# A hybrid encoder layer on eight cores: VectorE's sum of the next gates moved ahead of the output combination, and the sample's last four weight slabs kept out of the tiles' slab buffers

## The diff under test

On VectorE `mix(k)` moves from before the feed-forward piece `ffn(k, 11)` to after the sum `gates_z(k + 1)`. The sample's slabs 12 to 15 get other buffers: before, slab q lay in buffer q mod 6, so 12 and 13 in the two `fs` buffers, 14 in `h2T[1]` and 15 in `uT`; now 12 to 15 lie in buffers 2 to 5 (`h2T[1]` and the three in `uT`), each after slab q - 4. The `fs` buffers are thus free for the tiles after the sample's slabs 6 and 7. The load of slab q from 12 on therefore waits for the use and the store of slab q - 4 instead of q - 6, GpSimd issues the stores in a matching order, and all waits on these semaphores are adapted.

```diff
--- before.py
+++ after.py
@@ -169,8 +169,11 @@
         FS = [("ups", s) for s in range(8)] + [("dns", s) for s in range(8)]
         slot_s = [fs[0][:, :, :], fs[1][:, :, :], h2T[1][:, :, :]] + [uT[:, 8 * i:8 * i + 8, :] for i in range(3)]
 
+        hs = lambda q: q % 6 if q < 12 else q - 10
+        hn = lambda q: 16 * (q // 6 + 1) if q < 12 else 48
+
         def slab_s(q):
-            return slot_s[q % 6]
+            return slot_s[hs(q)]
 
         def used_s(q):
             return ("p_us", q + 1) if q < 8 else ("p_ds", q - 7)
@@ -463,7 +466,7 @@
                     elif kind == "ups":
                         if s == 0:
                             e.wait_ge(S("d_h2s"), 1)
-                        e.wait_ge(S("ld_sl%d" % (s % 6)), 16 * (s // 6 + 1))
+                        e.wait_ge(S("ld_sl%d" % hs(s)), hn(s))
                         pb = fring(("ups", s), "a_us", s + 1)
                         for m in range(4):
                             for kc in range(KC):
@@ -487,7 +490,7 @@
                         if s == 0:
                             e.wait_ge(S("d_us"), 8)
                         q = 8 + s
-                        e.wait_ge(S("ld_sl%d" % (q % 6)), 16 * (q // 6 + 1))
+                        e.wait_ge(S("ld_sl%d" % hs(q)), hn(q))
                         pb = fring(("dns", s), "d_ys", s + 1)
                         w = slab_s(q).rearrange("p a b -> p (a b)").rearrange("p (j n) -> p j n", n=128)
                         for j in range(32):
@@ -807,8 +810,8 @@
                             e.wait_ge(S("kv_outs"), 32)
                             e.wait_ge(S("p_ds"), 8)
                             e.wait_ge(S("st_sl3"), 48)
-                            e.wait_ge(S("st_sl4"), 32)
-                            e.wait_ge(S("st_sl5"), 32)
+                            e.wait_ge(S("st_sl4"), 48)
+                            e.wait_ge(S("st_sl5"), 48)
                         act(uT[:, s, :], bank(place[("up", u, s)]), AF.Relu, "a_re")
                     elif kind == "ups":
                         e.wait_ge(S("p_us"), s + 1)
@@ -1216,7 +1219,7 @@
                     return
                 tl, b = divmod(k - 1, 4)
                 if b == 0 and tl == 1:
-                    e.wait_ge(S("p_ds"), 7)
+                    e.wait_ge(S("p_ds"), 5)
                     e.wait_ge(S("st_sl2"), 48)
                 if b == 0 and tl >= 2:
                     e.wait_ge(S("p_up"), 32 * (tl - 1))
@@ -1386,7 +1389,6 @@
                 ffn(k, 10)
                 if main:
                     pm(k, 3)
-                    mix(k)
                 ffn(k, 11)
                 if k == 0:
                     e.wait_ge(S("d_mod"), 10)
@@ -1398,6 +1400,8 @@
                         ts(wout[:, h, :], wout[:, h, :], gmo[:, h:h + 1], ALU.mult, "d_wout" if h == 3 else None)
                 if k < NBLK:
                     gates_z(k + 1)
+                if main:
+                    mix(k)
                 if k + 2 <= NBLK:
                     hg(k + 2)
                 if k < NBLK:
@@ -1449,12 +1453,12 @@
 
             def load_sl(q):
                 src = wup_d[q] if q < 8 else wdn_d[q - 8].rearrange("p j n -> p (j n)").rearrange("p (a b) -> p a b", b=512)
-                e.dma_start(out=slab_s(q), in_=src).then_inc(S("ld_sl%d" % (q % 6)), 16)
+                e.dma_start(out=slab_s(q), in_=src).then_inc(S("ld_sl%d" % hs(q)), 16)
 
             def store_sl(q):
                 dst = wup_s[q] if q < 8 else wdn_s[q - 8].rearrange("p j n -> p (j n)").rearrange("p (a b) -> p a b", b=512)
-                e.wait_ge(S("ld_sl%d" % (q % 6)), 16 * (q // 6 + 1))
-                e.dma_start(out=dst, in_=slab_s(q)).then_inc(S("st_sl%d" % (q % 6)), 16)
+                e.wait_ge(S("ld_sl%d" % hs(q)), hn(q))
+                e.dma_start(out=dst, in_=slab_s(q)).then_inc(S("st_sl%d" % hs(q)), 16)
 
             e.wait_ge(S("p_mod"), 12)
             for q in range(3):
@@ -1477,13 +1481,18 @@
             e.wait_ge(S("d_nv"), 1)
             e.dma_start(out=ons_d, in_=nvec[:]).then_inc(S("st_outs"), 16)
             for q in range(6, 16):
-                nm, v = used_s(q - 6)
+                p = q - 6 if q < 12 else q - 4
+                nm, v = used_s(p)
                 e.wait_ge(S(nm), v)
-                e.wait_ge(S("st_sl%d" % (q % 6)), 16 * (q // 6))
+                e.wait_ge(S("st_sl%d" % hs(p)), hn(p))
                 load_sl(q)
-                if q >= 9:
+                if 9 <= q < 12:
                     store_sl(q - 3)
-            for q in range(13, 16):
+                if q == 11:
+                    store_sl(9)
+                if q >= 12:
+                    store_sl(q - 2)
+            for q in range(14, 16):
                 store_sl(q)
 
             for u in range(NMT):
@@ -1534,10 +1543,10 @@
             def load_slab(q):
                 u, i = divmod(q, 16)
                 if u == 0:
-                    e.wait_ge(S("st_sl%d" % (i % 6)), 16 * (i // 6 + 1))
+                    e.wait_ge(S("st_sl%d" % hs(i)), hn(i))
                 if q < 2:
-                    e.wait_ge(S("p_ds"), 5 + q)
-                    e.wait_ge(S("st_sl%d" % q), 48)
+                    e.wait_ge(S("p_us"), 7 + q)
+                    e.wait_ge(S("st_sl%d" % q), 32)
                 else:
                     nm, v = slab_free(q - 2)
                     e.wait_ge(S(nm), v)
```

## What the kernel has to compute

```python
h = rmsnorm(x, g_norm1) * (1 + sc1) + sh1
z = h @ w_in                                  # mLSTM q, k, v, o, gates i and f; attention q, k, v
h_m, attn, state = mixers(...)                # chunkwise mLSTM with gates, banded attention
h_m = rmsnorm(h_m, g_mlstm_out) * sigmoid(mo)
x = x + ga1 * (concat([h_m, attn]) @ w_out)
h2 = rmsnorm(x, g_norm2) * (1 + sc2) + sh2
u = square(relu(h2 @ w_up))                   # 1024 -> 4096
x = x + ga2 * (u @ w_down)                    # 4096 -> 1024
```

## Where the time went without the edit

| | before |
|---|---|
| median of 3 runs | 1857.59 us (1853.85 to 1859.99) |
| the profiled execution, own time | 1861.02 us |
| its span on the slowest core | 1859.2 us (cores 1853.3 to 1859.3) |
| TensorE matmul busy | 1710.2 us, 92% |
| VectorE busy | 972.1 us, 52% |
| ScalarE busy | 817.0 us, 44% |
| GpSimd busy | 79.0 us, 4% |
| granted TensorE clock by core | 0.966 to 0.972 |
| chain that ended last: TensorE, DMA, VectorE, ScalarE | 78%, 7%, 5%, 5% |

### Profiler output for the unedited kernel

One profiled execution on the slowest core, in us unless ns is written; L12 is line 12 of the kernel. 1 busy time (PEld: TensorE's weight loads), 2 busy tenths in 40 slices (PEclk: granted clock), 3 DMA queues, 4 the chain that ended last, 5 costly groups with the idle time before them and its releaser, 6 DMA issues.

```text
span 1859.2 us, 38583 instructions; the slowest of 8 cores (1853.3 to 1859.3 us)
## 1 busy us (share of the span) xinstructions
PE 1710.2 (92%) x13649; PEld 984.4 (53%) x13649; DVE 972.1 (52%) x2637; ACT 817.0 (44%) x1532; POOL 79.0 (4%) x144
## 2 busy tenths in 40 slices
PE   1498977887999999999999999999999999999997
PEld 0245545665555555555555555555555555555443
DVE  1567656665555555555555555565556555543210
ACT  1677534543553355335533553355335533542210
POOL 1000011010000000000000000000000000000000
PEclk9989986878999999999999999999999999999999
DMA  9997567697223432342234223422342234224543
GB/s 202 217 217 175 136 111 205 127 213 206 103 103 126 169 107 103 125 170 104 103 125 170 103 103 126 171 103 103 126 170 103 103 125 159 92 92 142 174 158 123
DMA packets 44360, 260.08 MB, mean 140 GB/s; under 512 B 5136, under 2 KB 9136, under 8 KB 18960
## 3 DMA queue, kind: packets, MB, share of 16 engines
q1 hardware_dynamic: 25872, 172.79, 27.3%
q0 software_dynamic: 18304, 84.83, 19.7%
HBM read 260.99 MB, written 34.48 MB: 159 GB/s over the span
## 4 chain that ended last, share of the span: by engine, by line
PE 78%; DMA 7%; DVE 5%; ACT 5%; issue 4%; DVEq 0%; POOL 0%; ACTq 0%; SPq 0%; POOLq 0%
PE psp L461 22%; PE psp L483 22%; PE psp L235 13%; PE psp L317 6%; PE psp L445 6%; DMA wdn_s<-sb_fs 2%; DMA wdn_s<-sb_uT 2%; ACT sb_uT L612 1%; DMA sb_h2T<-w_ada 1%; DMA sb_fs<-wup_s 1%; PE psp L413 1%; ACT sb_sq L612 1%; PE psp L435 1%; ACT sb_PmA L612 1%; PE psp L425 1%
## 5 line engine op out<-in xcount | busy, mean ns | idle before, releaser
L461 PE MATMUL psp<-sb_h2T,sb_fs 128*128 128x512 bf16 x2048 | 476.8, 380 | 4.2 <-DMA sb_fs<-wup_s 4.1
L483 PE MATMUL psp<-sb_uT,sb_fs 128*128 128x512 bf16 x2048 | 473.5, 379 | 0.0
L461 PEld LDWEIGHTS psp<-sb_h2T,sb_fs 128*128 128x128 bf16 x2048 | 193.0, 98 | 205.4 <-issue 6.9
L483 PEld LDWEIGHTS psp<-sb_uT,sb_fs 128*128 128x128 bf16 x2048 | 193.3, 98 | 201.2
L612 ACT ACTIVATE sb_uT<-psp 128x512 bf16<-128x512 f32 x288 | 171.9, 597 | 245.4 <-PE psp L461 236.9
L942 DVE SCALAR_TENSOR_TENSOR sb_xr<-psp,sb_modT,sb_xr 128x128 f32<-128x128 f32 (+1 forms) x320 | 120.0, 425 | 275.9 <-PE psp L445 149.4
L235 PE MATMUL psp<-sb_win,sb_hT 128*128 128x512 bf16 (+3 forms) x1056 | 237.5, 371 | 0.6 <-DVE sb_vf L947 0.4
L932 DVE TENSOR_TENSOR sb_uT<-sb_uT 128x512 bf16<-128x512 bf16 x256 | 108.4, 423 | 214.2 <-ACT sb_uT L612 213.8
L235 PEld LDWEIGHTS psp<-sb_win,sb_hT 128*128 128x128 bf16 (+1 forms) x1056 | 105.7, 102 | 108.2 <-issue 12.8
L612 ACT ACTIVATE sb_sq<-sb_xr 128x1024 f32<-128x1024 f32 x48 | 99.0, 2063 | 118.2 <-DVE sb_rs L952 88.8
L317 PE MATMUL psp<-sb_hT,sb_win 128*128 128x128 bf16 (+1 forms) x2112 | 128.5, 219 | 0.7 <-DVE sb_G L932 0.5
(11 more groups left out here) (214 smaller groups left out, 1751.5 us busy)
## 6 DMA issues: line engine op xcount, KB each, us to landing
sb_fs<-wup_s SPq DMA_DIRECT2D x64, 1024.0 KB, 4.9
sb_fs<-wdn_s SPq DMA_DIRECT2D x64, 1024.0 KB, 5.2
sb_xr<-xp SPq DMA_DIRECT2D x8, 2048.0 KB, 14.5
sb_xb<-xmb SPq DMA_DIRECT2D x32, 512.0 KB, 6.6
ym<-sb_xr POOLq DMA_DIRECT2D x64, 256.0 KB, 4.4
sb_xr<-xm POOLq DMA_DIRECT2D x12, 1024.0 KB, 7.1
sb_fs<-w_ada POOLq DMA_DIRECT2D x6, 1024.0 KB, 45.3
sb_h2T<-w_ada POOLq DMA_DIRECT2D x6, 1024.0 KB, 29.1
```

The source lines that it names most:

```text
L461: i = e.matmul(pb, lhsT=fs[q % 2][:, kc, (s % 4) * 128:(s % 4 + 1) * 128], rhs=h2T[u % 2][:, kc, :], start=(kc == 0), stop=(kc == KC - 1))
L483: i = e.matmul(pb, lhsT=w[:, j, :], rhs=uT[:, j, :], start=(j == 0), stop=(j == 31))
```

## On the chip

The edit cost 0.87% of the run time.

| | before | after |
|---|---|---|
| median of 6 runs | 1858.72 us | 1881.61 us |
| ratio of the times, 95% interval | | 1.0087 [1.0059, 1.0116] |
| the profiled execution, own time | 1861.02 us | 1870.16 us |
| its span on the slowest core | 1859.2 us | 1868.5 us |
| mean span of the 8 cores | 1856.4 us | 1865.2 us |

The account below looks back on a forecast made before the run. Limits: TensorE nearly always busy in the main stage, pausing for VectorE's gate copies; transfers around the sample's feed-forward. 1857.6 + 6 (reordering) - 2 (slabs) = 1861.6, taken as 1862 us, range 1853 to 1871.

Parts of the forecast that it names:

- The delay counts in full: 6 x 1.0 = +6 us: At tiles' last blocks, the moved combination starts the gate copies about 1.04 us later; TensorE already waits there: +6 us.
- The other blocks have slack: In blocks that do not end a tile, the moved combination was to cost nothing.
- slow-clock matmul time on the slabs' side: Around the sample's feed-forward: some slow-clock matmul time gained with the 6.4 us if late slabs land in time, about 8 us.
- -6.4 + 5, about -2 us: Sample's feed-forward: the tiles' first-slab wait disappears (-6.4 us), later slab 15 brings a new wait (+5); uncertain by 6.
- The strongest way to the other side: Sample's late slabs land in time: about 8 us gained against the 6, kernel 1856 us; faster had chance 0.12.

## Afterwards

### Why the prediction was wrong

The forecast was 1862 us, range 1853 to 1871: about 4 us over before (1857.6 us then), by +6 us for the reordering and -2 us for the slabs' buffers. The median became 1881.61 us, and the kernel slower by 0.87% [0.59%, 1.16%], some 16 us; the traces show +8.8 us in the mean span of the cores. The direction was right, two of the terms were not. The main cause of the outcome is the reordering at the tiles' last blocks, in the main stage (from about 535 to 1706 us, behind the sample's feed-forward), which grew by 11.7 us. With the combination moved alone the kernel took 1.0060 times [1.0042, 1.0078] the time before, with the same growth of the main stage (+11.4 us); with the whole change but the combination back in its old place at the tiles' ends, 1.0012 times [1.0001, 1.0024], with none (+0.1 us).

- **"The delay counts in full: 6 x 1.0 = +6 us" was right for the waits and half of the cost.** VectorE had done the combination while it waited for TensorE's projection. Moved behind the gates' sum, it lies on the path from the projection to the gate copies, VectorE's small copies of the gates which TensorE transposes, and TensorE's six waits for them, one at each tile end of the main stage, grew from 6.4 to 12.7 us, 1.05 us each. The other blocks have slack, as foreseen: no further waits of this kind showed.
- **The step that failed is that this term priced the pause alone and put the clock behind it at nothing,** without a reason, although the prediction counted slow-clock matmul time on the slabs' side. After three of the six longer pauses (2.1 to 2.2 us each, 1.0 to 1.3 before) the granted clock fell from 2.4 to 1.2 GHz, and the 16 matmuls behind took 5.30 us for 3.61: 1.7 us each, 5.1 us a core. The term is 11.7 us (main stage, 1172.3 to 1184.0 us), about twice the forecast. That the pause is enough for this was shown in the kernel before with delays of VectorE at the same place: with pauses of 1.5 to 1.6 us the clock fell on no core, with 1.9 to 2.0 us once on seven of the eight, with 2.2 to 2.3 us two or three times on each.
- **"-6.4 + 5, about -2 us" for the slabs had the wrong sign.** With the slabs' buffers changed alone the kernel was slower by 0.23% [0.13%, 0.33%], 4.3 us. The gain was read off the slowest core, where the wait for the tiles' first slab was 6.37 us; over the eight cores it ran from 0 to 6.4 us with a median of 3.1. The new wait, for the sample's last two slabs, was put at 5 us; after the change it is 8.2 to 11.5 us by core. The mechanism was right (the sample's slab 15 was requested at 430 us for 408), only both sizes were off: slab 15 was to land 5 to 10 us later, and it landed 13 us later. In the trace of the whole change the sample's feed-forward became 3.2 us longer, and 1.4 us came back behind it, where the first 8 matmuls on the tiles' slabs ran at full clock (1.89 us for 3.51, on the slowest core of each kernel).
- **A gain was not in the sum at all.** In the sample's own block VectorE scales the output weights between the combination and the gates' sum. With the combination out of the way the scaling starts earlier and the sum too, and TensorE's wait for the gates went from 4.7 to 2.9 us there, nearly alike on all cores (with the combination moved alone also 2.9, with the slabs' buffers alone 4.7; the lines are before, core 2, and after, core 5):

```profile
PE psp L345 <- ACT sb_lf L612: 4.7, 1, 4.7
```

```profile
PE psp L348 <- ACT sb_lf L615: 2.9, 1, 2.9
```

  That stage became 2.7 us shorter, and 3.0 us with the combination moved alone; how much of it is this wait and how much the granted clock, which is low there (0.71 to 0.79 by core from 252 to 331 us, in both kernels), was not separated.
- **The strongest way to the other side**, that the late slabs land in time, did not come: they were late on every core.

The sum by stage, -1.2 - 2.7 + 3.2 - 1.4 + 11.7 - 0.8 = +8.8 us, is the difference of the mean spans. The stages that the change acts on give +10.8 us of it; the first and the last row, -2.0 us, lie within what these stages differ by from run to run. The timed runs give more (an interval from 11 to 22 us on 1858.7), and so do the halves timed alone: +11.2 us with the combination moved and +4.3 us with the slabs' buffers, 15.5 us together. Where the timed runs lost more than the profiled one stays open. The slabs' part in the trace is to be taken with the spread of the sample's feed-forward: without the new buffers it took 111.7 to 114.7 us from run to run, with them 117.3 to 118.9; among the kernels run on one occasion, 114.6 and 114.7 without and 118.2 and 118.9 with.

### What to carry to other kernels

Before a step is moved behind another on an in-order engine, look whether it now runs in time in which that engine waits anyway: there it is free, and behind the wait it is on the path of all that follows. Price a longer pause of TensorE by the pause and by the matmuls that may follow at half clock; here the second (5.1 us) was nearly as much as the first (6.3 us). And a wait on the page of the slowest core is the extreme of eight: take its gain from the median of the cores (here 3.1 us for 6.4).

### What was not expected of the hardware

The drop of the clock is not a matter of one pause's length alone: of pauses of 2.1 to 2.2 us on one core, three were followed by half clock and three were not. On seven of eight cores after the change it came at every second pause (for instance on core 0 at 628, 1003 and 1379 us), on core 5 at the second, third and fifth. In the delay runs its number rose from none (1.6 us at the longest) to at most one (2.0 us, behind the longest of the six) to two or three (2.3 us) out of six, and the main stage grew by 2.7, 6.5 and 11.3 us: the waits of TensorE by 3.0, 5.4 and 7.0 us. So the cost of a longer pause rose faster than the pause. Why one pause is followed by half clock and the next of the same length is not stays open.
